# Three more slots for the experts' down tiles, and ScalarE's copies ahead of its SiLU, in a two-layer hybrid decoder

**Trace summary.** One profiled execution on the slowest core, in us unless ns is written; L12 is line 12 of the kernel. 1 busy time (PEld: TensorE's weight loads), 2 busy tenths in 40 slices (PEclk: granted clock), 3 DMA queues, 4 the chain that ended last, 5 costly groups with the idle time before them and its releaser, 6 DMA issues.

```text
span 1613.4 us, 22081 instructions
## 1 busy us (share of the span) xinstructions
PE 1469.5 (91%) x9618; PEld 704.7 (44%) x9618; DVE 443.1 (27%) x883; ACT 191.8 (12%) x406; POOL 212.8 (13%) x418
## 2 busy tenths in 40 slices
PE   7879898999998989798989989999899899898997
PEld 6657773444446857655333232233322322323222
DVE  7997752000002785931000101001001000010000
ACT  2122221000001313110000000000000000000000
POOL 5742258100001251200000000000000000000000
PEclk9899899999999989997999999999999999999999
DMA  5411012454534502025987879769878798798775
GB/s 197 158 53 54 27 40 84 149 151 149 153 94 144 184 27 80 27 95 200 402 334 299 313 284 388 311 258 393 309 274 327 288 368 314 277 388 307 273 302 171
DMA packets 91318, 348.75 MB, mean 216 GB/s; under 512 B 6736, under 2 KB 6736, under 8 KB 91216
## 3 DMA queue, kind: packets, MB, share of 16 engines
q1 hardware_dynamic: 91216, 347.27, 57.9%
HBM read 346.20 MB, written 1.05 MB: 215 GB/s over the span
## 4 chain that ended last, share of the span: by engine, by line
PE 70%; DVE 15%; DMA 10%; ACT 2%; issue 2%; POOL 1%; SPq 0%; ACTq 0%; DVEq 0%; POOLq 0%
PE ps L1172 31%; PE ps L1072 9%; DMA arena<-in_d_moe 9%; PE ps L1204 9%; PE ps L1099 5%; PE ps L789 3%; PE ps L1139 2%; PE ps L1036 2%; DVE arena L2056 1%; PE ps L928 1%; DVE arena L2038 1%; PE ps L918 1%; DVE arena L2039 1%; DVE arena L1935 1%; PE ps L1046 1%
## 5 line engine op out<-in xcount | busy, mean ns | idle before, releaser
L1204 PE MATMUL ps<-arena 128*32 128x512 f32 x1728 | 259.3, 631 | 43.7 <-DMA arena<-in_d_moe 43.7
L2258 DVE TENSOR_TENSOR arena<-arena,ps 128x256 f32<-128x256 f32 (+1 forms) x72 | 30.1, 420 | 472.6 <-ACT arena L1568 472.6
L1072 PE MATMUL ps<-guring,arena 128*128 128x512 f32 x352 | 154.7, 593 | 3.2 <-DVE arena L1812 1.8
L1204 PEld LDWEIGHTS ps<-arena 128*32 128x32 f32 x1728 | 65.8, 114 | 166.3 <-issue 100.9
L789 PE MATMUL ps<-arena,mring 128*128 128x256 f32 x576 | 133.7, 393 | 2.1 <-DVE arena L1812 2.1
L1172 PE MATMUL ps<-guring,arena 128*32 128x512 f32 x1056 | 128.2, 594 | 1.1 <-DVE arena L2258 0.7
L1172 PE MATMUL ps<-mring,arena 128*32 128x512 f32 x1056 | 128.2, 594 | 0.0
L1172 PE MATMUL ps<-e_all,arena 128*32 128x512 f32 x1056 | 127.8, 592 | 0.0
L1172 PE MATMUL ps<-arena 128*32 128x512 f32 x1056 | 127.8, 592 | 0.0
L789 PEld LDWEIGHTS ps<-arena,mring 128*128 128x128 f32 x576 | 113.1, 198 | 23.2 <-issue 3.5
L1072 PEld LDWEIGHTS ps<-guring,arena 128*128 128x128 f32 x352 | 65.9, 190 | 82.7 <-issue 80.7
(11 more groups left out here) (383 smaller groups left out, 1498.1 us busy)
## 6 DMA issues: line engine op xcount, KB each, us to landing
arena<-in_d_moe SPq DMA_DIRECT2D x144, 512.0 KB, 11.2
guring<-in_gu_moe SPq DMA_DIRECT2D x16, 2048.0 KB, 9.8
e_all<-in_gu_moe SPq DMA_DIRECT2D x16, 2048.0 KB, 9.2
mring<-in_gu_moe SPq DMA_DIRECT2D x16, 2048.0 KB, 10.0
arena<-in_gu_moe SPq DMA_DIRECT2D x16, 2048.0 KB, 10.5
mring<-in_mix_w SPq DMA_DIRECT2D x60, 516.0 KB, 4.4
guring<-in_gu_dense SPq DMA_DIRECT2D x44, 512.0 KB, 3.7
dring<-in_d_moe SPq DMA_DIRECT2D x32, 512.0 KB, 6.9
```

Of the source, the lines that this page charges most:

```text
L1072: ins = mm(ps[:, b, :], src[:, k, b * P:(b + 1) * P], w[:, kk_, :], start=(k == 0), stop=(k == KT - 1))
L1204: return mm(ps[32 * t:32 * t + 32, 3 + u // 4, :], mavT[:, s_, 2 * b + f % 2, 32 * j:32 * j + 32], dslots[f % R_MD][:, hf * 512:(hf + 1) * ...
L2258: tt_op(mav[rows, b, :], msil[rows, b, :], ps[rows, b, FC:2 * FC], ALU.mult) \
```

**Timings so far.**

| | us |
|---|---|
| median of 3 timed runs (1625.96 to 1631.12) | 1626.62 |
| the profiled execution, its own time | 1615.15 |
| its span | 1613.4 |
| PE busy | 1469.5 |
| DVE busy | 443.1 |
| POOL busy | 212.8 |
| ACT busy | 191.8 |

**Task.**

```python
logits = tokens @ router_w + router_b
top_logit, top_idx = lax.top_k(logits, 2)          # each token goes to 2 of 8 experts
gates = softmax(top_logit)
# for every expert e, with xs its tokens:
ys = (silu(xs @ w_gate[e]) * (xs @ w_up[e])) @ w_down[e]
# w_gate, w_up: 1024 x 2816,  w_down: 2816 x 1024, float32
out = sum over the two experts of a token of gate * ys
```

**Patch.** The number of slots for the experts' down tiles goes from 11 to 14. One of the new slots is taken from the free part of arena, the other two are its first 2048 columns, which the mixers used and which are free once the router's result is there (flag `router_s`). The slot of a tile is now counted on through the experts: tile f of expert v takes slot (22 v + f) % 14. So tile f follows tile f − 14 of the same expert, or tile f + 8 of the one before. The path for tokens that overflow an expert's 96 places (not taken with these inputs) keeps its 11 slots. Separately, ScalarE's copies of stage s − 1 now stand ahead of the SiLUs of stage s.

```diff
-R_MD = 11
+R_MD = 14
+R_ML = 11
@@
-        dslots = [dring[:, i, :] for i in range(R_D)] + [drest[:, i * D:(i + 1) * D] for i in range(R_MD - R_D)]
+        dslots = [dring[:, i, :] for i in range(R_D)] + [drest[:, i * D:(i + 1) * D] for i in range(R_MD - R_D - 2)] \
+            + [arena[:, i * D:(i + 1) * D] for i in range(2)]
@@
+        def md_slot(v, f):
+
+            return (NF * v + f) % R_MD if isinstance(v, int) and v < NE else f % R_ML
@@ moe_d, the loads of down tiles on SyncE
-                    if not isinstance(v, int) or v or f >= R_MD:
-                        r, m = md_read(v, f - R_MD) if f >= R_MD else md_read(v - 1, f + R_MD)
+                    i = md_slot(v, f)
+                    if isinstance(v, int) and v < NE:
+                        if NF * v + f >= R_MD:
+                            r, m = md_read(*divmod(NF * v + f - R_MD, NF))
+                            sp.wait_ge(r.sem, m)
+                        elif i >= R_MD - 2:
+                            sp.wait_ge(router_s.sem, 1)
...
-                    sp.dma_start(dslots[f % R_MD], d_rows(dw, f)).then_inc(md_full[f % R_MD], 16)
+                    sp.dma_start(dslots[i], d_rows(dw, f)).then_inc(md_full[i], 16)
@@ ScalarE
                     for s_ in range(3):
+                        if s_:
+                            turned(v, s_ - 1)
                         for b in range(NG):
...
                             A(msil[rows, b, :], ps[rows, b, 0:FC], ACT.Silu).then_inc(msil_ready.sem, 1)
-                        if s_:
-                            turned(v, s_ - 1)
                     turned(v, 2)
```

More of the change, by code:

```diff
@@ L279, in trunk @@
                   unit4(mring[:, :, :].rearrange("p r n -> p (r n)")[:, 0:4096]), unit4(take(4096)))
-        drest = take((R_MD - R_D) * D)
-        dslots = [dring[:, i, :] for i in range(R_D)] + [drest[:, i * D:(i + 1) * D] for i in range(R_MD - R_D)]
+        drest = take((R_MD - R_D - 2) * D)
+        dslots = [dring[:, i, :] for i in range(R_D)] + [drest[:, i * D:(i + 1) * D] for i in range(R_MD - R_D - 2)] \
+            + [arena[:, i * D:(i + 1) * D] for i in range(2)]
         tab_tmp = sb("tab_tmp", [P, 512])
@@ L423, in trunk @@
         x_ffn = flag("x_ffn", 4)
-        md_full = d_full_s + [ctx.enter_context(nc.semaphore(f"down_full{i}")) for i in range(R_D, R_MD)]
+        md_full = d_full_s + [ctx.enter_context(nc.semaphore(f"down_full{i}")) for i in range(R_D, R_ML)] \
+            + m_full[0:R_MD - R_ML]
         mg_used = flag("mg_used", 9)
@@ L626, in md_read, with md_before, md_count @@
             return my_done, v + 1
+        def md_slot(v, f):
+            return (NF * v + f) % R_MD if isinstance(v, int) and v < NE else f % R_ML
+        def md_before(i):
+            return D_UNITS // R_D if i < R_D else DEPTH * (M_UNITS // R_M) if i >= R_ML else 0
+        def md_count(v, f):
+            i = md_slot(v, f)
+            if isinstance(v, int) and v < NE:
+                return md_before(i) + (NF * v + f) // R_MD + 1
+            first = len(range(i, NF * NE, R_MD))
+            return md_before(i) + first + 2 * (v - NE) + f // R_ML + 1
         block = ctx.enter_context(nc.Block())
@@ L706, in moe_d @@
                 for f in fs:
-                    if not isinstance(v, int) or v or f >= R_MD:
-                        r, m = md_read(v, f - R_MD) if f >= R_MD else md_read(v - 1, f + R_MD)
+                    i = md_slot(v, f)
+                    if isinstance(v, int) and v < NE:
+                        if NF * v + f >= R_MD:
[3 more added lines that the diff above has]
+                            sp.wait_ge(router_s.sem, 1)
+                    elif isinstance(v, int) and f < R_ML and v % NE == 0:
+                        sp.wait_ge(my_done.sem, v)
+                    else:
+                        r, m = md_read(v, f - R_ML) if f >= R_ML else md_read(v - 1, f + R_ML)
                         sp.wait_ge(r.sem, m)
-                    sp.dma_start(dslots[f % R_MD], d_rows(dw, f)).then_inc(md_full[f % R_MD], 16)
+                    sp.dma_start(dslots[i], d_rows(dw, f)).then_inc(md_full[i], 16)
             def expert(v, w, last):
@@ L1182, in moe_gate_up @@
                             for u in (1, 2, 3):
-                                moe_down(k, u)
+                                moe_down(v, k, u)
             def moe_turn(v, s_):
@@ L1195, in d_arrived, with moe_down @@
             def d_arrived(v, f):
-                dense = D_UNITS // R_D if f % R_MD < R_D else 0
-                pe.wait_ge(md_full[f % R_MD], 16 * (dense + 2 * v + f // R_MD + 1))
-            def moe_down(f, u):
+                pe.wait_ge(md_full[md_slot(v, f)], 16 * md_count(v, f))
+            def moe_down(v, f, u):
                 g, hf = UOUT[u]
@@ L1204, in moe_down @@
                 return mm(ps[32 * t:32 * t + 32, 3 + u // 4, :], mavT[:, s_, 2 * b + f % 2, 32 * j:32 * j + 32],
-                          dslots[f % R_MD][:, hf * 512:(hf + 1) * 512],
+                          dslots[md_slot(v, f)][:, hf * 512:(hf + 1) * 512],
                           start=(f == 0 or (f == 8 and u >= 4 and down_tile(u, 0) != t)),
@@ L1240, in expert @@
                     d_arrived(v, 8 + i)
[L1241 to L1244, removed]
+                    moe_down(v, i, 0)
+                    moe_down(v, i, 5)
+                    moe_down(v, i, 4).then_inc(md_used.sem, 1)
+                    moe_down(v, 8 + i, 3)
                     for u in (0, 1, 2, 5):
-                        moe_down(8 + i, u)
+                        moe_down(v, 8 + i, u)
                     if i % 2:
-                        moe_down(7 + i, 4).then_inc(md_used.sem, 1)
-                        moe_down(8 + i, 4).then_inc(md_used.sem, 1)
+                        moe_down(v, 7 + i, 4).then_inc(md_used.sem, 1)
+                        moe_down(v, 8 + i, 4).then_inc(md_used.sem, 1)
                 if not last:
@@ L1256, in expert @@
                         for u in range(4):
-                            moe_down(f_, u)
+                            moe_down(v, f_, u)
                     for f_ in (f, f + 1):
-                        moe_down(f_, 4)
-                        moe_down(f_, 5).then_inc((my_done if f_ == NF - 1 else md_used).sem, 1)
+                        moe_down(v, f_, 4)
+                        moe_down(v, f_, 5).then_inc((my_done if f_ == NF - 1 else md_used).sem, 1)
             def experts(first):
```

**Outcome.** Run time went down by 4.6%.

| | before | after |
|---|---|---|
| median, us | 1626.29 (1610.26 to 1631.12, 4 runs) | 1548.51 (1545.89 to 1551.87, 4 runs) |
| the profiled execution's own time | 1615.15 | 1545.89 |
| its span | 1613.4 | 1544.2 |

The ratio is 0.9539, with a 95% interval of 0.9471 to 0.9607. The forecast was 1554 us for the median and 1542.4 us for the profiled execution. The kernel gained 69.3 us by the profiled executions, where 72.7 were forecast.

The account below looks back on a forecast made before the run. TensorE bounds the expert phase, held by waits for down tiles and ScalarE's copies and by a slower clock behind pauses. 18.2 + 39.7 + 14.8 = 72.7 us off 1626.62 gives 1554 us, range 1542 to 1590.

Parts of the forecast that it names:

- ScalarE's copies, 18.2 us: At the scatter and the loop over i, TensorE's waits for ScalarE's copies go: 9.4 + 8.8 = 18.2 us gained.
- its lower bound: Copies' gain could be 0 if the down tiles aren't there 1.2 or 2.4 us earlier.
- The dry stretch and the line of loads: Before the loop over i, 3.67 MB of earlier loads fill the idle DMA engines, served in order at 408 GB/s.
- The sum for the third expert: Unit 0 lands at 1024.7, tile 13 is 3.1 us early, tile 19 late by 0.3 us.
- What is left over, 4 us: Waits for down tiles fall from 43.7 us to 4 us, 0.5 us mean over eight experts: 39.7 us gained.
- The sign that the prediction named: In the profile after, TensorE's wait for down tiles falls from 43.7 us to under 10.
- The clock, 14.8 us: TensorE products that ran slow behind pauses of 2.1 us or more return to full clock: 14.8 us gained.
- The sum: Over the expert phase, 18.2 + 39.7 + 14.8 = 72.7 us gained.
- The 11.5 us between the profiled execution and the median: Timed median of the whole kernel lies 11.5 us above the profiled execution; taken as staying.
- Rival A: Expert loads set the pace, line at 400 to 388 GB/s: 1565 to 1595 us, middle 1575; chance 20%.
- Rival B: Expert tile slots bring next to nothing, only ScalarE's part is left: 1608 us; chance 6%.
- Rival C: In the expert phase, TensorE without pauses isn't granted full clock: slower from 146 us at lower level; chance 4%.

Follow-up runs that it names:

- second run: The changed kernel (14 slots, copies ahead, old order of loads) measured once more, nothing altered: 1549.52 us, ratio 0.9572 to the kernel before.
- the new order, fourteen slots: Changed kernel with loads reordered: unit 0, tiles 11-13, unit 1, tiles 14-17, unit 2, tiles 18-21, unit 3; 1535.94 us, again 1539.03 us.

**Why the prediction came out as it did, point by point.**

**ScalarE's copies, 18.2 us: right.** Both waits are gone, and with eleven slots the copies alone bring 16.9 us. The prediction had named the dependence on the tiles as its lower bound, but put no number on it: on top of the slots the copies bring 10.0 us.

**The dry stretch and the line of loads: right.** The sum for the third expert put the landing of unit 0 at 1024.7 − 957.5 = 67.2 us after the expert's start and that of tile 19 at 94.2. After, the issue of unit 0 at 998.8 has its landing 16.2 us later, and the chain has a piece that ends in the landing of tile 19:

```profile
L720 SPq DMA_DIRECT2D guring<-in_gu_moe x1: 378/378/378, 998.8 to 998.8; - x1
...
DMA to landing us min/median/max: 16.2/16.2/16.2
```

```profile
1027.31 14.44 DMA arena<-in_d_moe
```

That is 1015.0 − 947.4 = 67.6 and 1041.75 − 947.4 = 94.4 us. From unit 0 to tile 19 the model of one line served in order at 408 GB/s was good to 0.2 us here. Tile 19 was late by 0.99 us where 0.3 was worked out. The tile landed 0.2 us later than the sum had it, and TensorE needed it about 0.5 us earlier. That is an estimate: each of the four pauses of rows 2 had cost 0.13 us beyond its idle time.

**What is left over, 4 us: too small, 8.0 measured, and 10.8 in the second run.** This is the step that failed, in two ways. The sum was made for the third expert and the sixth, and their mean guessed for all.

First, the first expert was left out of it, and it has the largest pause, 3.29 us. It has no results of another expert to scatter, so it is 8 products short. Where nothing waits (the new order, fourteen slots) it takes 94.5 us from its first product to the next expert's, the others 97.7. Its loads are the same: tile 19 lands 94.0 us after the expert's start (93.4 to 96.1 in the next six), and TensorE is there at 90.8. The pause came back in each run of this order: 3.56 us with thirteen slots, 3.84 us in the changed kernel again, and 1.92 us with the old copies, which hold TensorE back by 1.2 us.

Second, the late landing in the sixth expert was taken for a property of that expert. It isn't one. In the two runs of the changed kernel, from the second expert to the seventh, SyncE issues unit 0 at the same point of the expert to a few hundredths of a microsecond, and it lands between 14.7 and 17.7 us later. In the sixth expert it had been 16.1 us before, and in these two runs it was, first and second:

```profile
DMA to landing us min/median/max: 14.7/14.7/14.7
```

```profile
DMA to landing us min/median/max: 17.7/17.7/17.7
```

In the first of them there is no pause in the sixth expert, in the second there is this one:

```profile
1344.58 6.20 PE L1231 MATMUL ps<-arena 128*32 128x512 f32 x40 [2.49 <-DMA arena<-in_d_moe]
```

The rate was the same while unit 0 was on its way, 409 GB/s in both:

```profile
1298.00:1309.00 11.00, 11.00 (x106) 3.62 (x102) 0.00 (x0) 1.24 (x3) 0.00 (x0) 1.00 1.03 409
```

```profile
1305.00:1318.00 13.00, 13.00 (x126) 4.33 (x126) 1.25 (x3) 2.00 (x5) 0.00 (x0) 1.00 1.03 409
```

In the second expert of the changed kernel unit 0 was in time and unit 3 landed 1.7 us later than in the third. Both moves are larger than the margins of under a microsecond that the sum worked with, and what makes a landing late at an unchanged rate stays open. In the second run the second expert has no pause and four of the next five have more than 0.8 us. Without the first expert the pauses come to 4.6 us in the one run and 6.9 us in the other. The sign that the prediction named, waits for tiles under 10 us, held in the first run alone.

**The clock, 14.8 us: too large by 3.0.** The falls behind the pauses at tile 13 are gone, but with the two pauses at tile 19 that stayed, 3.29 and 2.49 us, two falls stayed: 5.82 and 6.14 us for the 40 products, against 4.50. The 8 products of the last scatter took 5.40 us here, against 3.70 in the kernel before. The phase doesn't contain them, and they took 3.70 us in five of the other kernels too, with waits and without.

**A term that was left out: +3.5 us.** Thirty-two pauses became six, and each of the 26 cost about 0.13 us beyond its idle time.

**The sum.** 18.2 + 35.7 + 3.5 + 11.8 = 69.2 us, against 69.8 us by the phase. The start of the phase adds 0.4 and the tail takes back 1.0: 69.2 us of span.

**The 11.5 us between the profiled execution and the median.** I took it as staying. After, it is 2.6 us. The starts of the phases tell the likely reason: work that is the same in all kernels takes 744.7 us in one execution and 755.3 in another. The profiled execution of before reached the experts at 745.8 us, on the fast side of that spread. The other executions have no trace, so this isn't shown. The median's gain, 77.8 us, is larger than that of the profiled pair. The other three groups have the kernel before at 1618 to 1620 us. The forecast for the median was 5.5 us too high by luck as much as by its sum: this difference and the leftover waits have opposite signs.

**Rival A (the line is slower when it gets no rest): not seen.** The full line kept 409 GB/s over 55 us. What had spoken for rival A, margins under a microsecond, did cost time, but by the spread of the landings. The Trainium skill, "DMA: Bandwidth & Descriptors", section "Specifications", has a limit of about 358 GB/s for one core; by it an expert would need an estimated 96.6 us for its loads and 106.6 us in all. The measurement decides against that for this core running alone: the traced experts after take 97.8 to 99.7 us, but for the second with its pause (102.1 us) and the last (95.8 us), which loads nothing for a next one.

**Rival B (slots bring next to nothing): wrong** by the 59.9 us of the slots alone. **Rival C (the clock falls without a pause): wrong**, the granted clock is 1.00 over each expert without a pause, and the whole phase of 776.6 us of the best kernel is without a fall.

**What to carry to other kernels.**

In a queue that issues in order, look for a load that is free to go and stands behind one that must wait. Another order of the loads did as much here (57 us) as three more slots (60 us), and the profile shows the place as a stretch in which the DMA engines are empty just before the pauses. Once the line is full, put the load with the nearest use first; 2 MB in front of a tile is 5 us, and moving them behind all tiles was worth 12.5 us with fourteen slots. Work such a sum out for the first and the last turn of a loop by themselves, as these lack the work that hides the loads in the middle ones. And a margin that is smaller than the spread of the landings (3 us here) is no margin, however well the sum fits one expert.

**What the runs showed of the hardware that was not expected.**

A pause of TensorE costs 0.13 us more than the idle time that the profile shows (two pauses of 2.44 us together, 2.7 us longer per expert). The 16 DMA engines kept 409 GB/s over 55 us on one core. At that rate the same 2 MB load, issued at the same point of an expert, landed anywhere between 14.7 and 17.7 us later. And the stretch ahead of the experts, with the same work, varied by 10.5 us from execution to execution, 10.2 us of it on one chip. That is as much as the copies brought on top of the slots. A phase cut out of the trace doesn't have this spread: three executions without waits agreed to 0.02 us.
